# A hybrid decoder layer on eight cores: the last memory output in a buffer of its own, small operations and loads ahead of half-panel casts, two memory groups filled later

## The chip, the cores and the metric

The kernel runs as one program on the 8 cores of one Trainium2 chip. Each core works on its own 256 of the 2048 tokens and writes its own rows of the output; nothing is exchanged between cores. The metric is the device time of the slowest core, in microseconds (us). A run's time is 919.32 us in the median of the 2 runs of the kernel before (917.28 and 921.36).

## The reference

One layer over 2048 tokens of width 1024, in float32:

```python
h = rms_norm(x, norm1_g)
qa, ka, va, qh, fh, ih, gh = split(h @ w_in)        # attention 3 x 512, recurrence 4 x 512
ya = dilated window attention of 8 heads, patterns ((128, 1), (512, 4), (2048, 16)), joined by their log-sum-exp
f = lb + (1 - lb) * sigmoid(fh);  log_f = log(max(f, 1e-12));  k = (1 - lb) * sigmoid(-fh)
S_t = diag(f_t) S_{t-1} + k_t i_t^T;  o_t = S_t^T silu(qh)_t          # 4 heads of 128
yh = rms_norm(o, hg_onorm_g) * silu(gh)
x = x + concat(ya, yh) @ w_out
qm = rms_norm per head(rms_norm(x, norm2_g) @ w_mq, mq_norm_g)         # 4 heads of 256
km, vm = split(rms_norm(mem, mem_norm_g) @ w_mkv);  km = rms_norm per head(km, mk_norm_g)   # mem: 256 rows
x = x + softmax(qm km^T / 16) vm @ w_mo
x = x + square(relu(rms_norm(x, norm3_g) @ w_ff1)) @ w_ff2             # 1024 -> 4096 -> 1024
```

Each core needs context from the tokens ahead of its own (the recurrence's state, the keys and values of the windows), and it computes that context itself from the x of all tokens.

## The kernel before

**The arithmetic.** Matrix products are made in float32 accuracy from two float32r parts: of every operand there is a high part (a copy rounded to float32r, by ScalarE) and a low part (operand minus high part, by VectorE), and TensorE makes three matmuls for each product: high times high, high times low, low times high. So every weight panel that lands passes ScalarE and then VectorE before TensorE can use it.

**Three stages.** `decoder_layer` (L2637) lays out the memory and runs `project_context`, `mix` and `finish`, one behind the other, each a block with a program of its own for each engine. All order inside a stage is written out in the code; engines wait for each other on semaphores. At the end of a block all engines meet before the next begins. Buffers of the whole kernel (`ident`, `y`, `raw`) live in all three, `keep` lives through the first two, and each stage has its own.

**The projecting stage** (L150 on, names ctx_, keep_, raw). `x` and `mem` (transposed, `x_t`, and as rows, for the mean squares) are multiplied by 19 weight panels of 1024 x 512. A panel has two halves of 128 x 2048 numbers (1 MB): SyncE asks for each (`load_panel`, L347) when the raw buffer is free, ScalarE casts the high part (`high_weights`, L470), VectorE makes the low part (`low_weights`, L619). Odd panels have their half 0 in `keep_w_hi`/`keep_w_lo`. The matmuls go in slots: a slot i is one 128-row tile of x against one panel, 24 matmuls of which 12 use each half (L798), and its result is read by ScalarE from a bank of `ctx_acc`. Panel 0 is done for four tiles first (slots 0 to 3), panel 1 for the same four, and so on. A table says at which slot ScalarE and VectorE make the parts of a coming panel:

```python
for c in range(1, len(panels)):
    for half in range(2):
        split_at.setdefault(first_slot[c - 1] + half, []).append((c, half))
```

A step of ScalarE's loop over slots does, in this order: the exponent of a decay, the casts of that table, the casts and squares of coming x tiles, and the reading of the slot's bank. The exponent `key_dec` (L513) belongs to the "i" slot two steps back: it waits for VectorE/TensorE's suffix sum (`suffix_full`), and TensorE waits for it (by way of `ctx_key_dec`) at L835 to form the state. ScalarE's program ahead of the loop is: casts of x tiles 0 and 1 and of panel 0, `square(0)`, `square(1)` (row squares of x, L448), `high_part(3)`, `square(2)`, `square(3)`, `first_rstd(0)` (the reciprocal root for the first four tiles, L455 and L457); SyncE's is `load_x_t(3)`, `load_x(2)`, `load_x(3)`, `load_panel(1)`. A row tile x(2), x(3) goes into a buffer that a square has freed.

**The mixing stage** (L925 on, names mix_). Some 70 steps of attention units, with the recurrence and, as filling for TensorE, the projection of `mem` by w_mkv, in 64 triples of matmuls (`project(j)`): four memory groups of 16 triples, two results each. `fill_step(j)` (L855) says in which step triple j stands, `halves_at` and `sums_at` (L869, L875) derive from it when the weights' parts are made and when the results are normalized and written:

```python
if j < 20:
    return 7 + 2 * (j - FIRST_TRIPLES)
return j + (11 if j < 48 else 13)
```

The results (key rows e = 0 to 3, value rows e = 4 to 7) are copied by ScalarE (L1618) into `mem_out[:, e % 2]`, which is `keep["plain_out"]`, a buffer that ends with this stage, and stored to `kv_mem` (L1598, L1607) under `mem_stored[e % 2]`. At the end of the stage SyncE waits for all of these stores (L1275).

**The finishing stage** (L1856 on, names fin_). Panels of w_out (0, 1), w_mq (2, 3), w_mo, ff1 and ff2, all loaded by SyncE (L2034) into `raw`, cast by ScalarE (`high_weights`, L2133) and VectorE (`low_weights`, L2219), 128 x 2048 each half. With w_out, VectorE adds the product to x (`add`, L2242) and multiplies by the gain (`fin_xg`, L2244), TensorE turns the result (L2462) and VectorE makes its low part (`low_part`, L2226). Then queries (w_mq) with their norm (`first_q_scale` of ScalarE, `start_q_scale`/`finish_q_scale` of VectorE), scores against the memory keys `k_in` and values `v_in`, which SyncE loads from `kv_mem` (L2045, L2052), and the MLP.

The functions that the diff touches:

## Time and profile before

| what | value |
|---|---|
| median of 2 runs | 919.32 us (917.28 to 921.36) |
| profiled execution, its own time | 890.19 us |
| span of the profile (core 1, the slowest) | 888.4 us |
| spans of the 8 cores | 877.0 to 888.4 us |
| TensorE busy (matmuls) | 831.6 us, 94% |
| VectorE busy | 527.2 us, 59% |
| ScalarE busy | 445.4 us, 50% |
| GpSimd busy | 70.1 us, 8% |
| DMA | 149.85 MB, mean 169 GB/s |

The profile is of one execution, and its page is of that execution's slowest core; other cores can be asked for. Times in it are microseconds from the start of the span. Its own time and its span differ by what lies around the program. PE is TensorE, DVE is VectorE, ACT is ScalarE, POOL is GpSimd, SP is SyncE, whose work is issuing DMAs. "PEclk" is the granted clock of TensorE as a share of full speed (2.4 GHz); the other level is half of that. In a wait, the name behind the arrow is the engine, operation or DMA that came last before the waiting instruction could start. The stages run from 0 to about 404 us (projecting), to 599 us (mixing) and to the end (finishing).

### The profile page before, as it was taken

The numbers are of one execution on the slowest core, as the hardware profiler recorded it, in microseconds if no ns is written. First come the engines' busy times: TensorE is split into PE (matmuls) and PEld (weight loads), VectorE is DVE, ScalarE is ACT, GpSimd is POOL, SyncE is SP. The second block draws the span as 40 slices with busy tenths as digits, with TensorE's granted clock in tenths as the row PEclk, the third lists the DMA queues.
The fourth block names the chain that finished last, engine by engine and source line by source line (L and its number), as shares of the span: only waits on it lengthen the run. The fifth ranks groups of instructions, "written<-read, shape, count | busy, mean of one in ns | idle before, by whom it ended". The sixth has DMA issues, their size and how long they took to land. (4 is left out here: it accounts for less than half of the span.)

```text
span 888.4 us, 12445 instructions; the slowest of 8 cores (877.0 to 888.4 us)
## 1 busy us (share of the span) xinstructions
PE 831.6 (94%) x4570; PEld 696.1 (78%) x4570; DVE 527.2 (59%) x948; ACT 445.4 (50%) x742; POOL 70.1 (8%) x89
## 2 busy tenths in 40 slices
PE   4889999899999999999979899979889999999998
PEld 3668988788888888888868666767767898989896
DVE  5485655634774376726466779566566674646462
ACT  3664454446654566554335554654564464535350
POOL 0000100001100120200044053010000000000000
PEclk9989999999999999999999999998999999999999
DMA  7867257354343443224277587658442365555551
GB/s 212 242 208 231 95 176 250 120 186 168 119 168 111 171 143 142 95 96 160 100 173 205 140 235 208 162 197 303 138 174 96 111 221 190 191 190 190 190 190 48
DMA packets 44027, 149.85 MB, mean 169 GB/s; under 512 B 10304, under 2 KB 10688, under 8 KB 33856
## 3 DMA queue, kind: packets, MB, share of 16 engines
q1 hardware_dynamic: 37920, 138.05, 48.5%
q10 hardware_dynamic: 6048, 11.01, 3.3%
q8 instruction: 37, 0.61, 0.3%
q14 instruction: 22, 0.18, 0.1%
HBM read 135.90 MB, written 13.14 MB: 168 GB/s over the span
## 5 line engine op out<-in xcount | busy, mean ns | idle before, releaser
L2219 DVE TENSOR_TENSOR fin_w_lo<-raw,fin_w_hi 128x2048 fp32r<-128x2048 f32 x42 | 95.8, 2290 | 60.9 <-ACT fin_w_hi L2133 60.8
L2133 ACT ACTIVATE fin_w_hi<-raw 128x2048 fp32r<-128x2048 f32 x42 | 79.8, 1910 | 44.9 <-DMA raw<-in_w_ff 42.1
L798 PE MATMUL ctx_acc<-ctx_w_hi,keep_a_hi 128*128 128x512 f32 x208 | 84.3, 405 | 16.5 <-DVE ctx_w_lo L637 10.7
L619 DVE TENSOR_TENSOR ctx_w_lo<-raw,ctx_w_hi 128x2048 fp32r<-128x2048 f32 x27 | 61.8, 2290 | 59.2 <-ACT ctx_w_hi L470 59.2
L798 PE MATMUL ctx_acc<-ctx_w_lo,keep_a_hi 128*128 128x512 f32 x208 | 83.8, 403 | 0.0
L798 PE MATMUL ctx_acc<-ctx_w_hi,keep_a_lo 128*128 128x512 f32 x208 | 83.7, 402 | 0.0
L798 PE MATMUL ctx_acc<-ctx_w_hi,ctx_a_hi 128*128 128x512 f32 x200 | 78.1, 391 | 0.0
L798 PE MATMUL ctx_acc<-ctx_w_hi,ctx_a_lo 128*128 128x512 f32 x200 | 78.1, 390 | 0.0
L798 PE MATMUL ctx_acc<-ctx_w_lo,ctx_a_hi 128*128 128x512 f32 x200 | 78.0, 390 | 0.0
L2507 PE MATMUL fin_acc<-fin_a_hi,fin_w_lo 128*128 128x256 f32 x240 | 67.9, 283 | 0.0
L2507 PE MATMUL fin_acc<-fin_a_lo,fin_w_hi 128*128 128x256 f32 x240 | 67.9, 283 | 0.0
L2507 PE MATMUL fin_acc<-fin_a_hi,fin_w_hi 128*128 128x256 f32 x240 | 67.9, 283 | 0.0
L798 PEld LDWEIGHTS ctx_acc<-ctx_w_hi,keep_a_hi 128*128 128x128 f32 x208 | 39.8, 192 | 27.9 <-DVE ctx_w_lo L637 11.4
L441 POOL TENSOR_TENSOR ctx_key<-ctx_key,ctx_upper 128x512 f32<-128x512 f32 x14 | 25.1, 1791 | 348.4 <-ACT ctx_key L569 348.4
L470 ACT ACTIVATE ctx_w_hi<-raw 128x2048 fp32r<-128x2048 f32 x27 | 51.5, 1906 | 1.1 <-DMA raw<-in_w_in 1.1
L2530 PE MATMUL fin_total<-fin_w_hi,fin_u_hi 128*128 128x512 f32 x128 | 49.8, 389 | 0.0
L2530 PE MATMUL fin_total<-fin_w_lo,fin_u_hi 128*128 128x512 f32 x128 | 49.8, 389 | 0.0
L2530 PE MATMUL fin_total<-fin_w_hi,fin_u_lo 128*128 128x512 f32 x128 | 49.8, 389 | 0.0
L1654 ACT ACTIVATE mix_p_sb<-mix_p_sb,mix_o 128x192 f32<-128x192 f32 (+2 forms) x48 | 21.8, 454 | 52.3 <-DVE mix_o L1433 52.2
L798 PEld LDWEIGHTS ctx_acc<-ctx_w_hi,keep_a_lo 128*128 128x128 f32 x208 | 40.0, 192 | 9.9
L798 PEld LDWEIGHTS ctx_acc<-ctx_w_lo,keep_a_hi 128*128 128x128 f32 x208 | 39.9, 192 | 9.3
L2507 PEld LDWEIGHTS fin_acc<-fin_a_hi,fin_w_hi 128*128 128x128 f32 x240 | 46.1, 192 | 0.2
(317 smaller groups left out, 1989.3 us busy)
## 6 DMA issues: line engine op xcount, KB each, us to landing
raw<-in_w_in SPq DMA_DIRECT2D x36, 1024.0 KB, 6.0
raw<-in_w_ff SPq DMA_DIRECT2D x32, 1024.0 KB, 6.1
keep_y<-in_x_rows SPq DMA_DIRECT2D x16, 512.0 KB, 7.7
ctx_x_t<-in_x_t SPq DMA_DIRECT2D x15, 512.0 KB, 7.1
mix_m_w_raw<-in_w_mkv SPq DMA_DIRECT2D x14, 512.0 KB, 6.1
raw<-k_rows SPq DMA_DIRECT2D x23, 256.0 KB, 4.8
mix_v<-v_rows SPq DMA_DIRECT2D x20, 256.0 KB, 5.1
k_rows<-ctx_normed_out ACTq DMA_DIRECT2D x16, 256.0 KB, 2.6
```

The costliest lines, as they stand in the source:

```text
L441: pool.tensor_tensor(key[:, s.tile % RING], key[:, s.tile % RING], upper[:, HH:], ALU.mult).then_inc(key_ready, 1)
L470: act.activation(w_hi[c % 2][half], raw[:, half], ACT.Copy).then_inc(w_hi_ready[half], 1)
L619: dve.tensor_tensor(w_lo[c % 2][half], raw[:, half], w_hi[c % 2][half].bitcast(F32), ALU.subtract).then_inc(w_ready[half], 1)
L798: mm = pe.matmul(out, left, right, start=(k == 0 and j == 0), stop=(k == KT - 1 and j == 2))
L1654: act.activation(p_sb[:, x.ring, 0:x.keys], p_sb[:, x.ring, 0:x.keys], ACT.Exp, scale=-1.0, bias=o[:, HD:HD + 1], accum_out=o[:, HD + 1:HD ...
L2133: act.activation(w_hi[:, c % 2, half], raw[:, half], ACT.Copy).then_inc(w_hi_ready[half], 1)
L2219: dve.tensor_tensor(w_lo[:, c % 2, half], raw[:, half], w_hi[:, c % 2, half].bitcast(F32), ALU.subtract).then_inc(w_ready[half], 1)
L2507: mm = pe.matmul(out, left, right, start=(k == 0 and n == 0), stop=(k == KT - 1 and n == 2))
L2530: mm = pe.matmul(total[:, 2 * c + t], left, right, start=(q == 0 and k == 0 and n == 0), stop=(q == QUARTERS - 1 and k == KT - 1 and n == 2))
```

## The change

Five things are moved; nothing of the arithmetic changes.

1. **Projecting stage, start.** SyncE asks for half 0 of panel 1 right behind `load_x_t(3)`, ahead of `load_x(2)` and `load_x(3)`. ScalarE casts it behind `high_part(3)`, ahead of squares 2 and 3, and VectorE makes its low part ahead of `make_mean(0)`. VectorE's four small products with the identity (`diag`, which wait for its load) move into the loop, to step 3. Both halves of panel 2 stand one slot earlier in the table (3 and 4 in place of 4 and 5).
2. **The decay's exponent** moves from the start of step i + 2 to the end of step i + 1.
3. **`fill_step`**: triples 32 to 47 stand two steps later (j + 13 in place of j + 11), triples 48 to 63 one step later (j + 14 in place of j + 13).
4. **Border.** `plain_out` is now a list of two buffers, of which the second, `keep_late_out`, lives through the whole kernel. The store semaphores of `kv_mem` live on as well: the mixing stage waits at its end only for those of the even results, and the finishing stage's SyncE waits for the odd ones' ahead of `k_in` (key rows) and `v_in` (value rows).
5. **Finishing stage.** ScalarE's cast of panel 3's half 0 stands behind `first_q_scale(0, 0)` and `stage_q(0, 0)`; VectorE's low half of panel 2's half 0 behind `add(0, 1, 0)` and `low_part("x1", 0, 1)`, and of panel 3's half 0 behind `start_q_scale(0, 0)` and `finish_q_scale(0, 0)`.

```diff
 # project_context
-        for c in range(1, len(panels)):
+        split_at[0] = [(1, 1)]
+        for c in range(2, len(panels)):
             for half in range(2):
-                split_at.setdefault(first_slot[c - 1] + half, []).append((c, half))
+                split_at.setdefault(first_slot[c - 1] + half - (c == 2), []).append((c, half))
...
-                for half in range(2):
+                for half in range(1 if c == 1 else 0, 2):
...
             load_x_t(3)
+            for q in range(2):
+                sp.wait_ge(w0_ready[q], 1)
+            weight, column = panels[1]
+            sp.dma_start(raw[:, 0], io[f"w_{weight}"][column, :, 0]).then_inc(raw_landed[0], 16)
             load_x(2)
             load_x(3)
             load_panel(1)
...
             high_part(3)
+            high_weights(1, 0)
             square(2)
             square(3)
             first_rstd(0)
...
-                s = at(i - 2, "i")
-                if s:
...
-                    act.activation(key_dec[:, j % 2], suffix[:], ACT.Exp).then_inc(decay_ready, 1)
                 for c, half in split_at.get(i, []):
                     high_weights(c, half)
...
+                s = at(i - 1, "i")
+                if s:
...
 # fill_step
-    return j + (11 if j < 48 else 13)
+    return j + (11 if j < 32 else 13 if j < 48 else 14)
...
 # mix, SyncE at the end
-            for s in range(2):
-                sp.wait_ge(mem_stored[s], 16 * 2 * MEM_TILES)
+            sp.wait_ge(mem_stored[0], 16 * 2 * MEM_TILES)
...
 # mix, the last results
-                    act.activation(mem_out[:, e % 2], mem_acc[:, m], ACT.Copy, scale=mem_rstd[:, m:m + 1]).then_inc(mem_read, 1)
+                    act.activation(mem_out[e % 2][:], mem_acc[:, m], ACT.Copy, scale=mem_rstd[:, m:m + 1]).then_inc(mem_read, 1)
...
 # finish, SyncE
             for m in range(MEM_TILES):
+                sp.wait_ge(ahead["mem_stored"][1], 16 * MEM_TILES)
                 sp.dma_start(k_in[:, m], io["kv_mem"][m * P:(m + 1) * P, 0:D]).then_inc(const_landed, 16)
...
             for m in range(MEM_TILES):
+                sp.wait_ge(ahead["mem_stored"][1], 16 * 2 * MEM_TILES)
                 sp.dma_start(v_in[:, m], io["kv_mem"][m * P:(m + 1) * P, D:2 * D]).then_inc(mem_landed, 16)
...
 # finish, ScalarE
             read_q(0, 0)
-            high_weights(3, (0,))
             first_q_scale(0, 0)
             stage_q(0, 0)
+            high_weights(3, (0,))
             high_weights(3, (1,))
...
 # finish, VectorE
-            low_weights(2, (0,))
             add(0, 1, 0)
             low_part("x1", 0, 1)
+            low_weights(2, (0,))
             add(0, 1, 1)
...
-            low_weights(3, (0,))
             start_q_scale(0, 0)
             finish_q_scale(0, 0)
+            low_weights(3, (0,))
...
 # decoder_layer
+        late_out = sb("keep_late_out", [P, BANK])
...
-            keep["plain_out"] = mixing.enter_context(nc.sbuf_tensor("keep_plain_out", [P, 2, BANK], F32))
+            keep["plain_out"] = [mixing.enter_context(nc.sbuf_tensor("keep_plain_out", [P, BANK], F32)), late_out]
```

How the order of instructions changes, at three places. First ScalarE ahead of its loop over slots, in the kernel before; `ctx_sumsq` rows are the squares of x rows, `ctx_root` and `keep_rstd` the first reciprocal root, `keep_w_hi` half 0 and `ctx_w_hi` half 1 of panel 1, and the L556/L557 rows the reading of the first K bank:

```order
L448 ACTIVATE keep_y,ctx_sumsq<-keep_y 128x1024 x2
L463 ACTIVATE ctx_a_hi<-ctx_x_t 128x8x128
L448 ACTIVATE keep_y,ctx_sumsq<-keep_y 128x1024 x2
L455 ACTIVATE ctx_root<-ctx_mean 128x4
L457 ACTIVATE keep_rstd<-ctx_root 128x4
L470 ACTIVATE keep_w_hi<-raw 128x2048
L556 ACTIVATE ctx_squares<-ctx_acc,keep_rstd 128x512
L557 ACTIVATE ctx_z_rows<-ctx_acc,keep_rstd 128x512
L470 ACTIVATE ctx_w_hi<-raw 128x2048
```

And in the changed kernel (its line numbers are a few higher; the second `ctx_w_hi` row is panel 1's half 1 again):

```order
L453 ACTIVATE keep_y,ctx_sumsq<-keep_y 128x1024 x2
L468 ACTIVATE ctx_a_hi<-ctx_x_t 128x8x128
L475 ACTIVATE keep_w_hi<-raw 128x2048
L453 ACTIVATE keep_y,ctx_sumsq<-keep_y 128x1024 x2
L460 ACTIVATE ctx_root<-ctx_mean 128x4
L462 ACTIVATE keep_rstd<-ctx_root 128x4
L475 ACTIVATE ctx_w_hi<-raw 128x2048
L553 ACTIVATE ctx_squares<-ctx_acc,keep_rstd 128x512
L554 ACTIVATE ctx_z_rows<-ctx_acc,keep_rstd 128x512
```

The cast of half 0 has moved ahead of the two later squares, and with it the root stands behind it; half 1's cast has moved ahead of the first bank's reading.

Second ScalarE at the end of the mixing stage, before; `mix_o` is the last attention output, `mix_pt_sb` the turned probabilities, and the two L1618 rows the last two value results:

```order
L1626 ACTIVATE mix_gap<-mix_gap 128x24
L1648 ACTIVATE mix_pt_sb<-mix_pt 128x256 x2
L1618 ACTIVATE keep_plain_out<-mix_mem_acc,keep_rstd 128x512
L1640 ACTIVATE mix_o<-mix_o_acc 128x8x64
L1607 DMA kv_mem<-keep_plain_out 128x512
L1618 ACTIVATE keep_plain_out<-mix_mem_acc,keep_rstd 128x512
L1607 DMA kv_mem<-keep_plain_out 128x512
```

And after:

```order
L1633 ACTIVATE mix_gap<-mix_gap 128x24
L1655 ACTIVATE mix_pt_sb<-mix_pt 128x256 x2
L1647 ACTIVATE mix_o<-mix_o_acc 128x8x64
L1625 ACTIVATE keep_plain_out<-mix_mem_acc,keep_rstd 128x512
L1614 DMA kv_mem<-keep_plain_out 128x512
L1625 ACTIVATE keep_late_out<-mix_mem_acc,keep_rstd 128x512
L1614 DMA kv_mem<-keep_late_out 128x512
```

The attention output is now copied ahead of both results, so that copy and store of the first of them stand one row later, and the last one is stored from `keep_late_out`.

Third VectorE in the finishing stage, while the w_out panels are added, before; `fin_x` is the sum, `fin_xg` the sum times the gain, `fin_a_lo` the low part of the turned result, the first `fin_w_lo` row panel 1's half 1, the second and third panel 2's halves:

```order
L2219 TENSOR_TENSOR fin_w_lo<-raw,fin_w_hi 128x2048
L2242 TENSOR_TENSOR fin_x<-fin_acc,fin_x 128x512
L2244 TENSOR_TENSOR fin_xg<-fin_x,fin_g_rep 128x512
L2226 TENSOR_TENSOR fin_a_lo<-fin_turn,fin_a_hi 128x4x128 x2
L2219 TENSOR_TENSOR fin_w_lo<-raw,fin_w_hi 128x2048
L2242 TENSOR_TENSOR fin_x<-fin_acc,fin_x 128x512
L2244 TENSOR_TENSOR fin_xg<-fin_x,fin_g_rep 128x512
L2226 TENSOR_TENSOR fin_a_lo<-fin_turn,fin_a_hi 128x4x128
L2242 TENSOR_TENSOR fin_x<-fin_acc,fin_x 128x512
L2244 TENSOR_TENSOR fin_xg<-fin_x,fin_g_rep 128x512
L2219 TENSOR_TENSOR fin_w_lo<-raw,fin_w_hi 128x2048
```

And after:

```order
L2228 TENSOR_TENSOR fin_w_lo<-raw,fin_w_hi 128x2048
L2251 TENSOR_TENSOR fin_x<-fin_acc,fin_x 128x512
L2253 TENSOR_TENSOR fin_xg<-fin_x,fin_g_rep 128x512
L2235 TENSOR_TENSOR fin_a_lo<-fin_turn,fin_a_hi 128x4x128 x2
L2251 TENSOR_TENSOR fin_x<-fin_acc,fin_x 128x512
L2253 TENSOR_TENSOR fin_xg<-fin_x,fin_g_rep 128x512
L2235 TENSOR_TENSOR fin_a_lo<-fin_turn,fin_a_hi 128x4x128
L2228 TENSOR_TENSOR fin_w_lo<-raw,fin_w_hi 128x2048
L2251 TENSOR_TENSOR fin_x<-fin_acc,fin_x 128x512
L2253 TENSOR_TENSOR fin_xg<-fin_x,fin_g_rep 128x512
L2228 TENSOR_TENSOR fin_w_lo<-raw,fin_w_hi 128x2048
```

Panel 2's half 0 has moved behind one sum, its gained row and the low part of the turned result.

## Rows read from the trace of the kernel before

**Rows 1.** Page, part 1: busy time, share of the span, instructions
```profile
PE 831.6 (94%) x4570; PEld 696.1 (78%) x4570; DVE 527.2 (59%) x948; ACT 445.4 (50%) x742; POOL 70.1 (8%) x89
```

**Rows 2.** Cores: span and mean granted clock
```profile
core 0: 885.6 us, clock 0.983
core 1: 888.4 us, clock 0.985
```

**Rows 3.** Waits of PE, core 1: line, releaser: us in total, times, longest us
```profile
PE fin_turn L2462 <- PEq L932: 5.4, 1, 5.4
...
PE ctx_acc L798 <- DVE ctx_w_lo L619: 4.2, 2, 2.2
PE fin_turn L2462 <- DVE fin_xg L2244: 3.5, 1, 3.5
...
PE mix_mem_acc L1754 <- ACT keep_plain_out L1618: 0.6, 1, 0.6
```

**Rows 4.** Waits of PE, core 0
```profile
PE ctx_acc L798 <- DVE keep_w_lo L619: 4.5, 1, 4.5
...
PE ctx_acc L798 <- DVE ctx_w_lo L619: 3.3, 2, 1.9
```

**Rows 5.** Windows: length, busy us of each engine, PEclk, DMA share, GB/s
```profile
20.00:26.00 6.00, 5.05 (x22) 4.09 (x23) 4.01 (x4) 3.14 (x5) 0.00 (x0) 1.00 0.56 171
26.00:42.00 16.00, 11.71 (x52) 9.35 (x50) 5.43 (x12) 8.75 (x11) 0.00 (x0) 1.00 0.95 282
42.00:48.00 6.00, 5.90 (x19) 4.69 (x20) 5.21 (x12) 2.04 (x6) 0.00 (x0) 0.72 0.87 230
...
158.00:163.00 5.00, 4.51 (x13) 3.63 (x14) 3.94 (x4) 5.00 (x6) 0.00 (x0) 0.66 0.00 0
599.00:607.00 8.00, 7.28 (x25) 5.86 (x26) 6.52 (x7) 4.14 (x5) 0.00 (x0) 0.57 0.63 205
```

**Rows 6.** Timeline: start us, us, engine, line, operation [idle before <-releaser]; ACT, PE
```profile
34.96 1.92 ACT L470 ACTIVATE keep_w_hi<-raw 128x2048 fp32r<-128x2048 f32 x1 [2.12 <-DMA raw<-in_w_in]
...
39.16 1.91 ACT L470 ACTIVATE ctx_w_hi<-raw 128x2048 fp32r<-128x2048 f32 x1 [1.13 <-DMA raw<-in_w_in]
...
42.10 0.50 PE L798 MATMUL ctx_acc<-keep_w_hi,keep_a_hi 128*128 128x512 f32 x1 [4.38 <-DVE keep_w_lo L619]
...
47.28 0.21 ACT L525 ACTIVATE ctx_head_log<-ctx_head_mean 128x8 f32<-128x8 f32 x1 [2.75 <-DVE ctx_head_mean L735]
...
50.16 0.21 ACT L525 ACTIVATE ctx_head_log<-ctx_head_mean 128x8 f32<-128x8 f32 x1 [0.84 <-DVE ctx_head_mean L735]
...
52.07 1.91 ACT L470 ACTIVATE ctx_w_hi<-raw 128x2048 fp32r<-128x2048 f32 x1
```

**Rows 7.** DMA issues from 10 to 80: count, KB each, us from issue to landing
```profile
ident_sb<-in_ident SPq DMA_DIRECT2D x1, 64.0 KB, 12.7
```

**Rows 8.** Timeline near 158, ACT and PE
```profile
156.81 1.06 ACT L463 ACTIVATE ctx_a_hi<-ctx_x_t 128x1024 fp32r<-128x1024 f32 x1 [1.32 <-DVE ctx_x_t L606]
...
158.49 0.54 PE L835 MATMUL ctx_suffix<-ctx_log_hi,ctx_upto_r 128*128 128x512 f32 x1 [2.45 <-ACT ctx_key_dec L513]
```

**Rows 9.** Timeline at the border to the finishing stage
```profile
594.86 0.33 ACTq L1607 DMA_DIRECT2D kv_mem<-keep_plain_out  x1
...
595.73 0.69 DVE L1576 TENSOR_TENSOR keep_y<-mix_q 128x512 f32<-128x512 f32 x1
...
599.05 1.30 PE L2462 MATMUL fin_turn<-ident_sb,keep_y 128*128 128x128 f32 x5 [5.44 <-PEq L932]
```

**Rows 10.** Timeline in the finishing stage, DVE and PE
```profile
624.57 2.29 DVE L2219 TENSOR_TENSOR fin_w_lo<-raw,fin_w_hi 128x2048 fp32r<-128x2048 f32 x1 [1.12 <-ACT fin_w_hi L2133]
...
646.66 0.16 DVE L2260 TENSOR_SCALAR fin_q_mean<-fin_q_sumsq 128x2 f32<-128x2 f32 x1
...
647.88 1.10 PE L2543 MATMUL fin_total<-fin_k_t,fin_q_t 128*128 128x256 f32 x4 [2.59 <-issue]
...
658.35 0.41 PE L2552 MATMUL fin_total<-ident_sb,fin_p_sb 128*128 128x128 f32 x2 [1.05 <-DVE fin_pt_sb L2291]
```

More of the change, by code:

```diff
@@ L560, in _ @@
                         act.wait_ge(plain_stored[j % 2], 16 * (j // 2))
-                        act.activation(plain_out[:, j % 2], bank, ACT.Copy, scale=scale).then_inc(rows_read, 1)
+                        act.activation(plain_out[j % 2][:], bank, ACT.Copy, scale=scale).then_inc(rows_read, 1)
                         act.wait_ge(rows_read, s.read + 1)
-                        act.dma_start(destination(s), plain_out[:, j % 2]).then_inc(plain_stored[j % 2], 16)
+                        act.dma_start(destination(s), plain_out[j % 2][:]).then_inc(plain_stored[j % 2], 16)
                     elif s.kind == "f rows":
@@ L592, in _ @@
                         act.activation(keep["q"][:, :, s.head], two, ACT.Sigmoid).then_inc(sig_ready, 1)
+                s = at(i - 1, "i")
+                if s:
+                    j = s.of_kind
+                    act.wait_ge(suffix_full, j + 1)
+                    act.wait_ge(gain_full, max(j - 1, 0))
+                    functions(LOG_EXP)
+                    act.activation(key_dec[:, j % 2], suffix[:], ACT.Exp).then_inc(decay_ready, 1)
                 for n in squared_at.get(i, []):
@@ L680, in _ @@
                 gain_and_low(n)
+            low_weights(1, 0)
             dve.wait_ge(gains_landed, 32)
@@ L683, in _ @@
             make_rstd(0)
-            dve.wait_ge(ident_landed, 16)
-            dve.wait_ge(rstd_ready, 1)
-            for t in range(OWN_TILES):
-                dve.tensor_scalar(diag[:, t], ident[:], rstd[:, t:t + 1], None, ALU.mult).then_inc(diag_ready, 1)
             for i in range(NS + LAG + 1):
@@ L691, in _ @@
                     low_weights(c, half)
+                if i == RING - 1:
+                    dve.wait_ge(ident_landed, 16)
+                    dve.wait_ge(rstd_ready, 1)
+                    for t in range(OWN_TILES):
+                        dve.tensor_scalar(diag[:, t], ident[:], rstd[:, t:t + 1], None, ALU.mult).then_inc(diag_ready, 1)
                 s = at(i - 1)
@@ L1007, in mix @@
         key_squared = sem("key_squared")
-        mem_stored = [sem(f"mem_stored{s}") for s in range(2)]
+        mem_stored = ahead["mem_stored"]
         rows_landed = ahead["rows"]
@@ L1382, in memory @@
                         newton(dve, mem_chain, 4 * e, key_rstd[:, e], key_mean[:, e], mem_scratch[:])
-                        two = mem_out[:, e % 2].rearrange("p (h c) -> p h c", h=2)
+                        two = mem_out[e % 2][:].rearrange("p (h c) -> p h c", h=2)
                         dve.tensor_tensor(two, two, key_rstd[:, e].unsqueeze(2).broadcast_to([P, 2, MEM]), ALU.mult
@@ L1606, in memory @@
                         act.wait_ge(mem_read, e + 1)
-                        act.dma_start(mem_rows(e), mem_out[:, e % 2]).then_inc(mem_stored[e % 2], 16)
+                        act.dma_start(mem_rows(e), mem_out[e % 2][:]).then_inc(mem_stored[e % 2], 16)
                 for e in sums_at(s, 1):
@@ L2654, in decoder_layer @@
                      rows=[nc.alloc_semaphore(f"rows_landed{s}") for s in range(4)],
+                     mem_stored=[nc.alloc_semaphore(f"mem_stored{s}") for s in range(2)],
                      gains=nc.alloc_semaphore("gains_landed"), mask=nc.alloc_semaphore("mask_landed"), bias4=nc.alloc_semaphore("bias4_landed"),
```

8 lines of the change are left out of this document (2 added, 6 removed).

## The prediction, before the result was known

> **What bounds the kernel now.** I read the page first. TensorE is busy for 94% of the span [rows 1], so what matters is the 6% in which it stands still, and the stretches in which its clock is low. Next the cores: core 1, which has the profile, is the slowest at 888.4 us, core 0 stands at 885.6 us [rows 2]; a gain counts only if all cores near the top have it. Then the waits of the matmul engine on core 1 [rows 3] and core 0 [rows 4]. Leaving out the first weights' arrival, the reader is to see few long waits with a name on core 1: 4.4 us on the low half of panel 1, the only one that is shown below with its time, 42.10 [rows 6]; 4.2 us on panel 2's two halves, 2.5 us on the decay exponent (L513) [rows 8], 5.4 us at the border from the mixing stage to the finishing one, 3.5 us on the gained row x1 (fin_xg), 0.6 us on a memory output; and 2.6 us ahead of the first memory score [rows 10]. Last the windows [rows 5]: half clock (1.2 instead of 2.4 GHz) follows some of these waits. 6 us with a mean of 0.72 lose 6 x 0.28 = 1.7 us at 42, and the same again from 62 to 68; 5 us at 0.66 lose 1.7 us at 158; 8 us at 0.57 lose 3.4 us behind the border.
>
> The profiled execution took 890.19 us, 1.8 us more than its span; the runs shown have a median of 919.32 us, 3.3% higher. The sum is made against the execution and carried over as a ratio.
>
> **Panels 1 and 2, the early part.** The 4.38 us of wait began at 42.10 - 4.38 = 37.7; a slot is 24 matmuls, 5.6 us here (two slots from 26 to 37.7), half of it 2.8. Today panel 1's halves are asked for behind rows x(2) and x(3), and land at 34.96 and 39.16, 4.2 us apart for 1 MB [rows 6]. From 20 to 26 the DMA engines were busy for 0.56 of the time, against 0.95 from 26 to 42 [rows 5], since x(2) may only be asked for when a square has freed its buffer. The change asks for half 0 right behind x_t(3), near 21.3, in that hole of 6 x (0.95 - 0.56) = 2.3 us, of which I take 1.7. With 4.1 us per half panel and 2.0 per x row, in order and 1.7 us earlier at the end: half 0 at 29.4, x(2) 31.4, x(3) 33.4, half 1 at 37.5. That the queue lands in order rests on the identity of 64 KB, which took 12.7 us from issue to landing behind the panel [rows 7].
>
> The Trainium skill, "DMA: Bandwidth & Descriptors", section "Queues, rings and completion order", says that each DMA engine takes the descriptors of one issuing queue in ring order. The 12.7 us of that small load agree. The rule speaks against this change: the x rows are moved behind a transfer twice their size, and the first reciprocal root with them. Were the loads shared fairly instead, half 0 would come later and the root earlier.
>
> Half 0 is cast at 29.4 (1.9 us) and its low half made by 33.5 (2.2), 4 us ahead of the matmuls: the wait of 4.4 goes. Late next is half 1: 37.5 + 1.9 + 2.2 = 41.6, wanted at 37.7 + 2.8 = 40.5, so 1.1 us stay. The root comes about 2.5 us later, still before half 1's cast ends (39.4); the first K row is read then, while the matmul engine wants its bank only at slot 5, near 44. No cost. Panel 2's half 0 is cast today at 52.07, behind K rows that follow each other by 50.16 - 47.28 = 2.9 us [rows 6]; it now stands one slot earlier, behind K row 2: 39.4 + 1.3 for the first read + about 6.7 for two more = 47.4, low half by 51.6. Slots 4 and 5 end at 41.6 + 2.8 + 5.6 = 50.0: 1.6 us of wait. Half 1: low half by 55.9, behind the next row's chain, wanted at 54.4: 1.5 us. New waits 4.2 us, and I add half a low-clock stretch (0.9). Before: 4.4 + 4.2 + 2 x 1.7 = 12.0. The part is worth 12.0 - 5.1 = **6.9 us** on core 1; on core 0, 4.5 + 3.3 + 3.4 = 11.2, less 5.1 = **6.1 us**. Ends: 0 if x rows and panel only swap places, 12.0 if no new wait shows.
>
> **The decay exponent.** ScalarE is free at 156.81 - 1.32 = 155.5, then waits for and makes a cast of an x tile, and only behind it the exponent, for which the matmul engine, ready at 158.49 - 2.45 = 156.0, waits [rows 8]. Now the exponent (0.6 us) stands ahead of that cast: done at 156.1. The cast isn't later, since its own input comes at 156.8. 2.5 + 1.7 of low clock = **4.2 us** on core 1; **0** on core 0, whose view names no such wait. Ends 0 and 4.2.
>
> **Free steps in the mixing stage.** Triples 32 to 47 run two steps later, 48 to 63 one. The 0.6 us on the memory output [rows 3] have room now. But one triple more (3 matmuls, 0.7 us) stands in a stretch in which the engine is full, and VectorE's small casts move past a score or, near the end, between the two joins. I take **+0.6 us**, between -1.5 and +2.
>
> **Border.** Today the last output's store is issued at 594.86, VectorE's last write ends at 595.73 + 0.69 = 596.4, and the next stage starts at 599.05 [rows 9]. With that store out of the way VectorE ends the stage, at best 1.3 us earlier. But the next-to-last store is still waited for, and goes out a step later than it did, near 594.2: 0.7 us ahead of the last one today. I take **0.8 us**. SyncE's new waits on the odd buffer concern stores issued well before the loads behind them; what is queued there (panels 2 and 3) waits for casts anyway. Ends 0 and 1.3, and 1.7 more if a low-clock stretch less follows.
>
> **Finishing stage.** The low half at 624.57 to 626.8 stands ahead of the sum whose turn the matmul engine awaits; VectorE is free at 624.57 - 1.12 = 623.4 [rows 10]. Swapped, fin_xg is ready at 624.8 instead of 628.2, about when the half slot ends: the 3.5 us go. Late next is the low half itself: the turned part is split until 626.8, + 2.2 = 629.0, wanted at 628.3, and it delays the second sum behind it: I keep 1.3 us of new wait, net 2.2. Then q_mean ran at 646.66 behind a cast; it now needs only ScalarE's squares (about 642.8), so the 2.59 us ahead of the scores go, but panel 3's half 0 is ready at 648.1 instead of 646.7, while the matmuls that want it started at 649.0: 0.9 us net. Panel 4's first half is asked for 1.4 us later, its cast stands ahead of an exponent, and the transposition at 658.35, late by 1.05 us already [rows 10], takes half of it back: 0.4 net. Together **2.6 us**; ends 0 and 6.1 (3.5 + 2.6).
>
> **Sum.** Core 1: 6.9 + 4.2 + 0.6 + 0.8 + 2.6 = 15.1, to 873.3 us. Core 0: 6.1 + 0.6 + 0.8 + 2.6 = 10.1, to 875.5 us, now the slowest. The slowest falls by 888.4 - 875.5 = 12.9 us. 890.19 - 12.9 = 877.3 us, a ratio of 0.9855; 919.32 x 0.9855 = **906.0 us**, 1.4% faster.
>
> **Rivals.**
> *A. The waits really go.* If my new waits (4.2 early, 3.5 in the finish) and low-clock stretches don't show, core 0 gains 11.2 + 2 + 1.3 + 6.1 = 20.6 us: 890.19 - (20.6 - 2.8) = 872.4, times 1.033 = 901 us; with border and clock in its favour on all cores, 896. For it: the waits stand in few places, with a full engine between. Against: the 2.9 us per K row, behind which both halves of panel 2 stand.
> *B. The gain is handed on.* x rows behind the half panel, the score chain behind the casts, and the border nothing, since the even store is waited for as late as the odd one was; that is also the case that the longer-lived buffer doesn't do what it says. The slowest core gains 4 us: 886, so 915 us.
> *C. Slower, by the clock.* Waits of 2.5 us and, at panel 2, of about 2 were followed by half clock, 1.7 us each time [rows 3, 5]. The change turns four long waits into some ten of 0.7 to 1.6 us. If each brings the clock down, ten stretches cost 17 us against 12.9 won: 894.3, so 924 us. It decides from eight new stretches on. Against it: all the long waits of today and the time behind the border bring five such stretches (1.7, 1.7, 1.7 and 3.4 us), fewer than the new short ones would have to.
>
> **Chances.** Forecast (the slowest gains 7 to 16 us) 0.55, A 0.22, B 0.13, C 0.05; the other 0.05 is for a median at the level of the profiled execution. A measurement of this kernel can tell about 2% from no change. Faster by over 2%: A and the last, 0.27; slower by over 2%: C's far end, 0.04; within: 0.69. Range: high end just over B, 918. The low end would be A's 896; but one execution of this kernel stands 29 us under the median shown, so the changed kernel's may too, at 877: I go to 876. The likeliest case alone is 902 to 912.
>
> **What would show it.** Right: no wait of the matmul engine over 1.7 us between 30 and 70, panel 1's low halves done near 33.5 and 41.6; no wait on the exponent near 150; the next stage 2.2 to 3.0 us behind VectorE's last write; none on fin_xg; the score's wait replaced by one under 2 us on a cast. Wrong: panel 1's half 1 lands at 39 or later; panel 2's first cast waits for a DMA; a new wait over 2 us in the finish; more low-clock stretches than before; a core without the 158 us wait that doesn't gain 8 us.

## The result and the profile after

The changed kernel took 888.09 us in the median of 27 runs, the kernel before 906.45 us in the median of 26 beside them. The ratio is 0.9901, with a 95% interval of 0.9866 to 0.9936: about 1% faster. It compares only runs in the chip's faster state, and so it is not the quotient of the two medians (0.980). A second comparison (experiment 10) gave 0.9867 (0.9835 to 0.9898). In 15 of the 27 runs at least one pair of neighbouring cores showed a lower clock and set the time, as in the profile below; the 12 runs without such a pair took 878 to 885 us, 880 in the median. Of the kernel before, the 22 runs without one that stand beside experiments 1 to 4 took 888 to 895 us, 892 in the median. So part of the distance between the two ratios is the pairs': 880 against 892 is 0.987.

That profile's own execution took 890.13 us. Its cores, of which 0 and 1 are the neighbours with the lower clock, beside [rows 2]:

```profile
core 0: 888.3 us, clock 0.958
core 1: 883.6 us, clock 0.958
core 2: 873.3 us, clock 0.994
...
core 4: 878.9 us, clock 0.988
```

The same kernel's cores in the second comparison (experiment 10), in which no pair stood out:

```profile
core 0: 870.3 us, clock 0.990
core 1: 879.0 us, clock 0.988
...
core 6: 866.5 us, clock 0.993
```

The slowest undisturbed core is at 879 us in both, against 888.4: 9.4 us less. Which core it is changes between executions, so I compare stages by the median core as well. "Projecting" is the time to the first matmul of the mixing stage, "mixing" from there to the first of the finishing stage, "finishing" to the last matmul; medians over the cores without a lower clock, worked out from the timelines. (Core 1 of the kernel before ends the projecting stage at 447.3 us, and not at 404 as the overview of its profile has it.)

| kernel (undisturbed cores) | projecting | mixing | finishing |
|---|---|---|---|
| before (8) | 443.1 | 149.1 | 287.8 |
| changed (6) | 434.0 | 150.2 | 284.6 |
| changed, experiments 5 and 10 (8 and 8) | 435.2, 435.5 | 148.9, 149.4 | 284.5, 284.4 |

The gain is in the first and the last stage; the middle one stands still. How far such medians scatter is seen in the experiments below that leave a stage as it was: 442.5 to 443.9 us for projecting (experiments 2 to 4), 148.6 to 149.4 for mixing (1, 4, 6, 11 and 12), 286.6 to 288.6 for finishing (1 to 3, 6, 11 and 12).

**The early part.** The windows of core 0 that answer to those of core 1 in [rows 5] (length, busy of each engine, PEclk, DMA share, GB/s):

```profile
20.00:26.00 6.00, 4.98 (x21) 4.06 (x22) 3.59 (x4) 3.14 (x5) 0.00 (x0) 1.00 0.75 227
26.00:42.00 16.00, 14.87 (x65) 11.94 (x64) 8.14 (x11) 8.76 (x11) 0.00 (x0) 1.00 0.98 300
42.00:48.00 6.00, 6.00 (x27) 4.88 (x26) 4.48 (x15) 3.93 (x9) 0.00 (x0) 1.00 0.77 279
```

The DMA engines' share from 20 to 26 is 0.75 instead of 0.56, TensorE is busy for 14.9 of the 16 us behind it instead of 11.7, and the clock stays full where it was 0.72. No core of this execution has a half-clock stretch between 25 and 430 us; in the kernel before every core has at least one between 40 and 70. The casts and the matmuls that wait, core 0, beside [rows 6] (start us, us, engine, line, operation, idle before and its releaser):

```profile
29.88 1.92 ACT L475 ACTIVATE keep_w_hi<-raw 128x2048 fp32r<-128x2048 f32 x1 [1.83 <-DMA raw<-in_w_in]
...
33.55 1.06 ACT L453 ACTIVATE keep_y<-keep_y 128x1024 f32<-128x1024 f32 x1 [0.56 <-DMA keep_y<-in_x_rows]
...
37.38 1.92 ACT L475 ACTIVATE ctx_w_hi<-raw 128x2048 fp32r<-128x2048 f32 x1 [1.93 <-DMA raw<-in_w_in]
...
47.27 1.91 ACT L475 ACTIVATE ctx_w_hi<-raw 128x2048 fp32r<-128x2048 f32 x1
```

```profile
41.68 0.50 PE L806 MATMUL ctx_acc<-ctx_w_hi,keep_a_hi 128*128 128x512 f32 x1 [1.13 <-DVE ctx_w_lo L625]
...
51.65 0.47 PE L806 MATMUL ctx_acc<-ctx_w_hi,keep_a_hi 128*128 128x512 f32 x1 [1.36 <-DVE ctx_w_lo L625]
...
56.35 0.50 PE L806 MATMUL ctx_acc<-ctx_w_hi,keep_a_hi 128*128 128x512 f32 x1 [1.67 <-DVE ctx_w_lo L625]
```

The wait of 4.4 us on half 0 is gone, on all cores; 1.13 us on half 1 and 1.36 and 1.67 us on panel 2 are what is late next.

**The finish.** VectorE and TensorE on core 4, beside [rows 10] of core 1:

```profile
616.68 0.69 DVE L2253 TENSOR_TENSOR fin_xg<-fin_x,fin_g_rep 128x512 f32<-128x512 f32 x1
...
618.82 0.69 DVE L2235 TENSOR_TENSOR fin_a_lo<-fin_turn,fin_a_hi 128x512 fp32r<-128x512 f32 x1 [1.44 <-ACT fin_a_hi L2081]
619.43 2.28 DVE L2228 TENSOR_TENSOR fin_w_lo<-raw,fin_w_hi 128x2048 fp32r<-128x2048 f32 x1
```

```profile
621.86 0.47 PE L2516 MATMUL fin_acc<-fin_w_hi,fin_a_hi 128*128 128x512 f32 x1 [0.96 <-DVE fin_w_lo L2228]
...
638.43 0.47 PE L2516 MATMUL fin_acc<-fin_w_hi,fin_a_hi 128*128 128x512 f32 x1 [1.87 <-DVE fin_w_lo L2228]
...
648.15 0.41 PE L2561 MATMUL fin_total<-ident_sb,fin_p_sb 128*128 128x128 f32 x2 [1.61 <-DVE fin_pt_sb L2300]
```

The gained row now stands ahead of the low half, its wait (3.5 us) and the one ahead of the scores (2.6 us) are gone; the casts that were passed are waited for instead, 0.96 and 1.87 us. The last line, the wait on `fin_pt_sb`, was 0.6 or 1.0 us before and is 0.6 to 2.4 us over the cores here.

### The profile page after: what moved, and what is told of

It reads as the page before. It is cut to its first block and busy times, and to the rows that moved or that the text cites. A ratio compares the mean times of both kernels' runs of the same rounds, so it can differ in the third digit from the quotient of the medians.

```text
span 888.3 us, 12444 instructions; the slowest of 8 cores (866.7 to 888.3 us)
## 1 busy us (share of the span) xinstructions
PE 846.8 (95%) x4570; PEld 709.4 (80%) x4570; DVE 525.3 (59%) x948; ACT 446.0 (50%) x742; POOL 67.3 (8%) x89
```

## The experiments

The theory of terms is the prediction's own: each part moves the waits that were counted, and the sum is the change. Against it stood that the gain is handed on to later waits, and, once the profile of the changed kernel was seen, that the change itself brings on the pairs of cores with a low clock. Experiments 1 to 4 and 6 make one part each.

**1. The early part alone**

```diff
+        split_at[0] = [(1, 1)]
+        for c in range(2, len(panels)):
...
+                split_at.setdefault(first_slot[c - 1] + half - (c == 2), []).append((c, half))
...
             load_x_t(3)
...
+            sp.dma_start(raw[:, 0], io[f"w_{weight}"][column, :, 0]).then_inc(raw_landed[0], 16)
...
             high_part(3)
+            high_weights(1, 0)
```

(VectorE's low half and its `diag` products move along, as in the whole change.)

> Only the early loads and casts are moved (half 0 of panel 1 ahead of x rows 2 and 3, panel 2 a slot earlier); all else is as before. Theory of terms: the projecting stage ends 5.0 us earlier on the cores that had no wait on the exponent (440 to 435) and 7 us earlier on the others, the mixing and finishing stages are unchanged within 1 us in the median core; waits on panels 1 and 2 of 1.1, 1.4 and 1.7 us, no half clock from 20 to 70 us; the wait on the exponent (2.4 us) stays on about half of the cores. Time: ratio 0.993. Rival, the gain is handed on: stage end earlier by under 3 us, ratio 0.998. Rival, clock in pairs: in half of the runs two neighbouring cores show a mean clock of 0.96, 12 us longer, caused by this part; then the ratio is 1.000 or above and the other three kernels of this call show no such pairs.

Ratio 0.9933 (0.99 to 0.9966). The median core's projecting stage fell from 443.1 to 436.0; on the cores without a wait on the exponent it ended at 431.7 to 434.2, before at 437.6 to 441.7. This is the term as forecast. Nor does the early part bring on the pairs with a low clock: two of its ten runs had one, beside 9 of 31 of the kernel before. The wait on the exponent stayed on four cores, and was up to 4.31 us, on core 7:

```profile
151.23 1.06 ACT L468 ACTIVATE ctx_a_hi<-ctx_x_t 128x1024 fp32r<-128x1024 f32 x1 [1.32 <-DVE ctx_x_t L612]
152.19 0.58 ACT L519 ACTIVATE ctx_key_dec<-ctx_suffix 128x512 f32<-128x512 f32 x1
```

```profile
152.92 0.76 PE L843 MATMUL ctx_suffix<-ctx_log_hi,ctx_upto_r 128*128 128x512 f32 x1 [4.31 <-ACT ctx_key_dec L519]
```

The cast waits for its x tile, and the matmul engine, which is earlier now, waits behind it: 2.0 to 4.3 us on these four cores, 1.3 to 2.7 on four cores before. So without the exponent's move part of the early gain is handed on to this wait.

**2. The moved memory triples alone**

```diff
-    return j + (11 if j < 48 else 13)
+    return j + (11 if j < 32 else 13 if j < 48 else 14)
```

> Only the memory triples 32 to 63 are moved to later steps. Theory of terms: projecting and finishing stages unchanged; the mixing stage 0.6 us longer (-1.5 to +2) in the median of the undisturbed cores; the 0.6 to 0.8 us wait on the plain output is gone. Ratio 1.0007. Rival, clock in pairs: this part sits in the stage where two neighbouring cores stood at a clock of 0.81 for 150 us in the changed kernel; if it is the cause, such pairs (mean clock 0.96, 12 us longer) show up in about half of these runs and in none of the kernel before, ratio 1.005 to 1.01.

Ratio 1.0027 (0.9994 to 1.0061): not told from no change. The median core's mixing stage is 149.5 us against 149.1, which is no more than the scatter. Three of the ten runs had a pair with a low clock, so these triples don't bring them on either. Of the matmul engine's waits in the mixing stage, core 2 here, then core 2 of the kernel before:

```profile
PE mix_o_acc L1776 <- ACT mix_pt_sb L1648: 2.0, 2, 1.0
...
PE mix_o_acc L1776 <- issue: 0.4, 1, 0.4
```

```profile
PE mix_o_acc L1776 <- issue: 1.7, 2, 1.4
...
PE mix_mem_acc L1754 <- ACT keep_plain_out L1618: 0.8, 1, 0.8
```

The 0.8 us on the plain output went, and 1.3 us of the time with no named releaser; 2.0 us on the turned probabilities (`mix_pt_sb`) came at this line, while the core's other waits on them, 6.8 us before, came to 5.3. And the stage's end got longer, from 4.80 to 5.19 us between TensorE's last matmul and the next stage; experiments 3 and 8 show why.

**3. The late buffer alone**

```diff
+        late_out = sb("keep_late_out", [P, BANK])
...
-            for s in range(2):
-                sp.wait_ge(mem_stored[s], 16 * 2 * MEM_TILES)
+            sp.wait_ge(mem_stored[0], 16 * 2 * MEM_TILES)
```

> Only the late output buffer and its semaphores. Theory of terms: from TensorE's last matmul of the mixing stage to the first of the finishing stage 0.7 to 0.8 us less (4.8 to 4.05 on cores that start 1.97 us behind VectorE's last write), nothing else; ratio 0.999. Rival: the next-to-last store is waited for as late, 0 us, ratio 1.000. Rival, clock in pairs: no pairs at 0.96 beyond those of the kernel before.

Ratio 1.0006 (0.9986 to 1.0026): nothing to be seen in the time. In the trace (core 1) the finishing stage starts 1.53 us behind VectorE's last write, on six of eight cores; in the kernel before it was never under 1.96 us:

```profile
583.04 0.33 ACTq L1606 DMA_DIRECT2D kv_mem<-keep_late_out  x1
...
583.91 0.69 DVE L1575 TENSOR_TENSOR keep_y<-mix_q 128x512 f32<-128x512 f32 x1
...
586.13 0.87 PE L2463 MATMUL fin_turn<-ident_sb,keep_y 128*128 128x128 f32 x3 [4.33 <-PEq L932]
```

TensorE stands still for 4.33 to 4.36 us on these cores and stood still for 4.8 on most cores before: 0.5 us, and not the 0.7 to 0.8 expected. In the kernel before the last store was issued 3.55 us ahead of the next stage and landed 1.52 us ahead of it; with that store out of the way VectorE's last write, 1.53 us ahead, holds the border.

**4. The moves in the finishing stage alone**

```diff
-            low_weights(2, (0,))
             add(0, 1, 0)
             low_part("x1", 0, 1)
+            low_weights(2, (0,))
```

(and the two moves of panel 3's half 0, on ScalarE and VectorE)

> Only the three moves in the finishing stage. Theory of terms: the wait of 3.5 us on fin_xg and that of 2.6 us ahead of the scores go, two waits on fin_w_lo of 0.95 and 1.9 us come, the one on fin_pt_sb grows from 1.05 to 2.2 us: 2.1 us less, and up to 1.7 more where a half-clock stretch goes; ratio 0.997. Rival, handed on: under 1 us, ratio 0.999. Rival, clock in pairs: no pairs at 0.96 beyond those of the kernel before.

Ratio 0.9961 (0.9946 to 0.9976); median core 284.0 instead of 287.8 us. That is more than the stages that no edit touches scatter (286.6 to 288.6). The waits are as expected but for the last: on fin_pt_sb it is anything from 0.6 to 4.3 us, core by core, where it was 0.6 or 1.0.

**5. The whole change again, 6. the exponent alone, 7. all but the triples, 8. all but the late buffer**, on one chip.

> The whole change again, beside the other three kernels of this call. Theory of terms: runs without a pair of cores at 0.96 have their slowest core at 877 to 884 us, against 888 to 893 of the kernel before, ratio of these 0.987; stages in the median core: projecting 435, mixing 150, finishing 285 us. Rival, clock in pairs: if the change brings the pair state on, about half of the ten runs have a pair with mean clock 0.96 and stand at 887 to 893 us, the kernel before in this call in fewer than a fifth; if it was that chip's, both kernels have it alike here.

All seven runs of the kernel before beside these had a pair of cores at a mean clock of 0.92 to 0.96, and five of six of the changed one had one as well (down to 0.86). So the change isn't needed for the pairs; that rival falls. They also leave no ratio of undisturbed runs here. The undisturbed cores of the changed kernel are as forecast: slowest 876 to 884 us, against 884 to 891 us for the kernel before.

```diff
 # 6
-                s = at(i - 2, "i")      (start of the step)
+                s = at(i - 1, "i")      (end of the step before)
```

> Only the decay's exponent is moved. Theory of terms: the wait of 1.3 to 2.7 us near 158 goes on the cores that had it, with its half-clock stretch of 3.4 us; these cores end the projecting stage at 443 instead of 447, the others stay at 438 to 442; the slowest core gains 3 to 4 us, ratio 0.996. Rival, handed on: the time is lost again at the next cast, ratio 1.000.

Ratio 0.9887, but with an interval of 0.9723 to 1.0052 it says nothing. The stages do: the projecting stage ends at 443.0 us at the latest instead of 447.3, in the median core at 441.1 instead of 443.1, and the wait is 1.2 us at most. The exponent on core 4, now ahead of the cast that it stood behind in [rows 8]:

```profile
154.33 0.59 ACT L592 ACTIVATE ctx_key_dec<-ctx_suffix 128x512 f32<-128x512 f32 x1
155.75 1.06 ACT L463 ACTIVATE ctx_a_hi<-ctx_x_t 128x1024 fp32r<-128x1024 f32 x1 [0.83 <-DVE ctx_x_t L606]
```

The slowest core ends this stage 4.3 us earlier than in the kernel before (and 5.2 to 6.3 earlier than in experiments 2 to 4, which leave the stage as it was); the four fastest end it at 436.0 to 440.7 us, beside 437.6 to 441.7, which is nothing clear of the scatter. This is the term as forecast (4.2 and 0), from one execution.

The ratios of experiments 1 to 4 multiply to 0.993. From there to the 0.987 of the whole change about 5 us are left, which is the size of the exponent's part; the intervals are too wide for more than that.

```diff
 # 7: the whole change, but
     return j + (11 if j < 48 else 13)
```

> The whole change but for the memory triples, which stay where they were. Theory of terms: the triples alone measured 1.0027 beside the kernel before, and in that kernel the border was held by the last store (3.55 us ahead of the next stage); without them the border is 1.53 us behind VectorE's last write and the stage 0.5 to 2 us shorter than with the whole change, so this kernel is 0 to 2 us faster than the whole change, ratio to the kernel before 0.985 to 0.987. Rival: the moved triples were worth something beside the rest, and this one is 1 us slower than the whole change. Rival, clock in pairs: if these triples bring the pairs on, this kernel has them in at most one run in ten.

No run of this kernel was without a pair, so its ratio (0.9953, 0.9791 to 1.0114) can't be read, and it shows once more that the triples aren't the pairs' cause. Its four undisturbed cores have a mixing stage of 147.9 us in the median, against 148.9 and 149.4 in the whole change (experiments 5 and 10). But experiment 9, whose mixing stage is the same as this one, has 149.5 us on its four undisturbed cores. So these traces don't tell whether the moved triples gain or lose.

```diff
 # 8: the whole change, but
-            keep["plain_out"] = [mixing.enter_context(nc.sbuf_tensor("keep_plain_out", [P, BANK], F32)), late_out]
+            keep["plain_out"] = mixing.enter_context(nc.sbuf_tensor("keep_plain_out", [P, 2, BANK], F32))
```

> The whole change but for the late buffer: both outputs in the mixing stage's own, all stores waited for at its end. Theory of terms: with the triples moved the last store is issued late, and the next stage starts 3.55 us behind it: from TensorE's last matmul of the mixing stage to the finishing stage 5.2 us instead of 4.05, ratio 0.0013 above that of the whole change. Rival: the border is held by something else and is as long as with the late buffer, 4.05 us.

As expected, in the trace. Six of its eight cores start the next stage 3.54 to 3.56 us behind the last store and 5.2 us behind TensorE's last matmul (two are later still); seven of eight cores of the whole change 3.55 to 3.62 us behind the next-to-last store and 4.04 to 4.11 us behind TensorE's last matmul. Core 1 of experiment 5, the whole change:

```profile
576.47 0.33 ACTq L1614 DMA_DIRECT2D kv_mem<-keep_plain_out  x1
...
577.36 0.69 DVE L1583 TENSOR_TENSOR keep_y<-mix_q 128x512 f32<-128x512 f32 x1
577.61 0.33 ACTq L1614 DMA_DIRECT2D kv_mem<-keep_late_out  x1
...
580.02 0.87 PE L2471 MATMUL fin_turn<-ident_sb,keep_y 128*128 128x128 f32 x3 [4.04 <-PEq L940]
```

The two parts belong together. With the triples moved the last store is issued 1.64 us behind TensorE's last matmul instead of 1.24, and VectorE ends 2.1 us behind that matmul instead of 2.8, so that it no longer limits what the buffer can gain. The late buffer takes away 1.15 us (5.19 to 4.04), where alone it was worth 0.5; against the kernel before 0.76 us are left (4.80 to 4.04).

**9. Panel 2 two slots earlier, without the moved triples, and 10. the whole change beside it**

```diff
-                split_at.setdefault(first_slot[c - 1] + half - (c == 2), []).append((c, half))
+                split_at.setdefault(first_slot[c - 1] + half - 2 * (c == 2), []).append((c, half))
...
     return j + (11 if j < 48 else 13)
```

> The whole change without the moved triples, and panel 2's half casts two slots earlier instead of one (steps 2 and 3). Theory of terms: in the changed kernel panel 2's halves wait 1.4 and 1.7 us for casts that stand behind a K row each; one step earlier both low halves are ready near 48.2 and 52.2, ahead of their matmuls (50.3 and 53.1), so both waits go; 3.0 us less than without this step, stages in the median core 431, 148, 285 us; the slowest core among those without a pair at 0.96 at 872 to 876 us, ratio 0.982. Rival, handed on: the K row behind the cast comes 1.9 us later and the matmul engine waits for its bank or the next panel instead, gain under 1 us, ratio 0.985.

Ratio 0.9834 (0.9804 to 0.9863), beside 0.9867 (0.9835 to 0.9898) for the whole change: the lowest ratio here, but the intervals overlap, and this one holds what was expected (0.982) and what the rival gives (0.985). The waits on panel 2 are 0 to 1.3 us, but the cast now waits for its own load, and later waits show (core 4; ScalarE, then TensorE):

```profile
45.57 1.92 ACT L475 ACTIVATE ctx_w_hi<-raw 128x2048 fp32r<-128x2048 f32 x1 [2.48 <-DMA raw<-in_w_in]
```

```profile
54.27 0.50 PE L806 MATMUL ctx_acc<-ctx_w_hi,keep_a_hi 128*128 128x512 f32 x1 [1.28 <-DVE ctx_w_lo L625]
...
111.50 0.50 PE L806 MATMUL ctx_acc<-ctx_w_hi,keep_a_hi 128*128 128x512 f32 x1 [1.43 <-DVE ctx_w_lo L625]
...
149.80 0.47 PE L843 MATMUL ctx_suffix<-ctx_log_hi,ctx_upto_r 128*128 128x512 f32 x1 [0.99 <-ACT ctx_key_dec L598]
```

The projecting stage ends at 434.4 us in the median of four cores, and not at the 431 expected; the whole change had 434.0 to 435.5. So the trace speaks for the rival, that the gain is handed on: the cast can't start before its load has landed (2.48 us of waiting).

> The whole change, beside the kernel before and the version above on the same chip. Theory of terms: ratio 0.987 where runs have no pair at 0.96, slowest core 877 to 884 us; 4 to 5 us above the version with panel 2 two slots earlier.

The ratio is as expected (0.987). The version above is 3 us below by the two ratios (0.0033), where 4 to 5 were expected; with intervals of 5 to 6 us neither is told from the other.

**11. The early part without panel 2's slot**

```diff
-                split_at.setdefault(first_slot[c - 1] + half - (c == 2), []).append((c, half))
+                split_at.setdefault(first_slot[c - 1] + half, []).append((c, half))
```

> Only the early part, and in it panel 2's casts stay in steps 4 and 5. Theory of terms: the waits on panel 1 are as in the whole change (0 to 1.1 us), those on panel 2 are about 4 and 2 us instead of 1.4 and 1.7, and a half-clock stretch follows the longer one; the projecting stage ends 3 to 5 us later than with the shift (median core near 439). Rival: the shift is worth nothing, as the fourth K row is done by then anyway; waits of 1.4 and 1.7 us.

One execution, beside experiment 1: the median core's projecting stage ends at 440.1 instead of 436.0 us. Core 1's waits on panel 2:

```profile
53.34 0.77 PE L806 MATMUL ctx_acc<-ctx_w_hi,keep_a_hi 128*128 128x512 f32 x1 [2.92 <-DVE ctx_w_lo L625]
...
58.26 0.50 PE L806 MATMUL ctx_acc<-ctx_w_hi,keep_a_hi 128*128 128x512 f32 x1 [0.58 <-DVE ctx_w_lo L625]
```

The first is 2.9 to 4.2 us over the cores. Of the 7 us of the early part, 4 hang on two numbers in a table. All of the early part but these two numbers brings 3 us.

**12. The load's place alone**

```diff
             load_x_t(3)
...
+            sp.dma_start(raw[:, 0], io[f"w_{weight}"][column, :, 0]).then_inc(raw_landed[0], 16)
             load_x(2)
```

> Only SyncE's order is changed: half 0 of panel 1 is asked for behind x_t(3), ahead of x rows 2 and 3; the casts stay behind the squares and the root. Theory of terms (the queue lands in its order): squares and root end near 35.5, half 0 is cast from 35.5 and ready at 39.6 to 40, half 1 is cast at 38.7 and ready near 43; waits of the matmul engine of 1.9 us on half 0 and 0.5 us on half 1, against 4.4 us before; about half of the early gain. Rival (loads share the queue fairly, or order does not matter): half 0's cast starts at 34 to 35 as before behind late rows and the wait stays at 4 us.

Core 1, ScalarE and TensorE:

```profile
32.40 1.06 ACT L452 ACTIVATE keep_y<-keep_y 128x1024 f32<-128x1024 f32 x1 [3.19 <-DMA keep_y<-in_x_rows]
...
33.92 1.06 ACT L452 ACTIVATE keep_y<-keep_y 128x1024 f32<-128x1024 f32 x1 [0.38 <-DMA keep_y<-in_x_rows]
...
35.73 1.90 ACT L474 ACTIVATE keep_w_hi<-raw 128x2048 fp32r<-128x2048 f32 x1
...
38.67 1.91 ACT L474 ACTIVATE ctx_w_hi<-raw 128x2048 fp32r<-128x2048 f32 x1
```

```profile
40.75 0.50 PE L802 MATMUL ctx_acc<-keep_w_hi,keep_a_hi 128*128 128x512 f32 x1 [2.79 <-DVE keep_w_lo L623]
```

The cast of half 0 has no idle time ahead of it: the load is there, and only the squares and the root hold it. Half 1 is cast at 38.67 us by order of the program, not later. The wait is 2.8 us on this core and 0 to 3.5 over all, the stage ends at 440.1 us in the median core: 3 of the 7 us come from the load. That is also where experiment 11 ends, in which panel 1's casts are moved as well. So moving these casts adds nothing that the traces show, and the other 4 us come with panel 2's; whether panel 2's would bring them without the rest was not run.

## Why the prediction was right, and where it was not

**Forecast and measured.** The ratio 0.9855 lies below the first interval (0.9866 to 0.9936) by 0.001 and inside the second (0.9835 to 0.9898). The likeliest case held: faster, by under 2%. Rival A (waits really go) needed 872 us for the execution, B 886, C 894, the forecast 877.3; undisturbed executions of the changed kernel were at 878 to 885, 880 in the median: all of them above the forecast, and the slowest of them near B.

**The time in us missed by more than the ratio.** 906.0 was 0.9855 times 919.32. The step that failed is this last one, that the level of the two runs shown is the kernel's: with 26 runs the kernel before was at 906.45, and undisturbed at 892 (beside experiments 1 to 4). The prediction gave a chance of 0.05 to this case, and its range reached down to 876 for it; the range of its waits alone would have ended at 896, above the 888.09 measured. That the time lies in the range is owed to this allowance and not to the sum.

**Early part: right, but for the clock.** Half 0 cast at 29.4 (measured 29.88), x(3) landed at 33.4 (33.55), half 1 cast at 37.5 (37.38), low halves at 33.5 and 41.6 (34.1 and 41.6), waits of 1.1, 1.6 and 1.5 us (1.13, 1.36, 1.67). The second x row lands behind the half panel, as reckoned: the trace has its square at 33.55 us, and the half panel's cast at 29.88. The Trainium skill, "DMA: Bandwidth & Descriptors", section "Queues, rings and completion order", has each DMA engine take the descriptors of a ring in order; this trace agrees with it. The root, which this delays, cost nothing, as forecast. The half-clock stretch that I kept didn't come (PEclk 1.00 from 42 to 48 us, and no half clock up to 430). Of the signs, "no wait over 1.7 us" held in the execution shown, and elsewhere but for two cores of the whole change: 1.98 us (experiment 5) and 2.60 us (experiment 10). 6.9 us forecast, 7.1 us measured in the median core.

**Exponent: right.** 4.2 us on the cores that had the wait and 0 on the others; measured 4.3 for the slowest core, by one execution. Which cores have it changes between executions; beside the early part it would have grown (experiment 1), which the sum hadn't seen.

**Free steps: size open, one step missing.** +0.6 us forecast; the stage with the border came to -0.2 to +1.1 us against a forecast of -0.2, and the triples alone to +0.4 us in the median core's stage and to +2.4 us (-0.5 to +5.4) in the time. None of this is told from the forecast. The wait on the plain output went, as said. Not in the sum was that the last store moves with the triples, from 1.24 to 1.64 us behind TensorE's last matmul, which lengthens the border by 0.4 us.

**Border: right in size, by two halves that I had not seen.** 0.8 us forecast for the border; TensorE's last matmul to the next stage fell from 4.80 to 4.04 us. That the next-to-last store decides was right for the whole change; without the moved triples VectorE's last write decides (experiment 3). The sign given for it, a start 2.2 to 3.0 us behind VectorE's last write, missed: it is 1.95 to 2.03 us in experiment 10. That the border's worth depends on the moved triples (0.5 us alone, 1.15 with them) was not in the prediction.

**Finish: right.** 2.6 us forecast; 3.2 to 3.4 in the median core, 3.8 alone. The new waits were put at 1.3 and 1.7 us and measured 0.96 and 1.87. The transposition behind fin_pt_sb was put at a loss of 0.5 us (0.9 net became 0.4), and was anything from nothing to 3.3. With it a sign of being wrong came, a new wait over 2 us in the finish: this wait is 2.2 to 3.3 us on two to four of the eight cores in each of the three executions of the whole change. The stage gained what was forecast and more all the same; the other cores don't have it.

**Core 0 as the slowest: wrong.** The prediction compared two cores of one execution as if each kept its waits. In the next executions another core was the slowest; the fall of the slowest (9.4 us) was held to 12.9 by that comparison, while the cores' mean fell by 11 us.

## What to carry to other kernels

Where a wait of TensorE is for a cast, follow the cast's own order on its engine: four of the seven us of the early part came from two entries of a table, three from one load, by one execution each. A step that moves work to a stage's end changes what holds the border, so measure such edits together and apart. A median over eight cores of one execution moves by up to 2 us with nothing changed, so a term of 1 us isn't read from one. And a level from two runs is no base for a time: forecast a ratio, and give the base a range of its own.

## What the runs showed of the hardware that I had not expected

Two neighbouring cores (0 and 1, 2 and 3, 4 and 5, or 6 and 7) together can have a granted clock of 0.81 for 150 to 160 us, while the others have full clock. In the profile of the changed kernel this is the whole mixing stage. Windows of it, core 0 and then core 2 of the same execution:

```profile
470.00:490.00 20.00, 18.05 (x116) 16.61 (x115) 10.71 (x39) 12.17 (x41) 5.23 (x10) 0.81 0.46 128
550.00:570.00 20.00, 19.77 (x131) 14.50 (x131) 10.17 (x44) 11.40 (x35) 0.00 (x0) 0.81 0.51 141
```

```profile
470.00:490.00 20.00, 17.91 (x140) 16.07 (x138) 12.70 (x46) 11.80 (x39) 4.47 (x11) 1.00 0.57 149
550.00:570.00 20.00, 19.63 (x131) 17.21 (x127) 11.08 (x54) 14.18 (x44) 0.00 (x0) 1.00 0.85 217
```

It isn't tied to that stage. In experiments 7 and 9 it stands in the projecting stage, from 25 to 185 us, which then ends at 450 to 454 us instead of 431 to 437; one pair of experiment 7 has it in both stages. Experiment 9, core 2 and then core 0 of the same execution:

```profile
30.00:180.00 150.00, 149.27 (x673) 128.50 (x672) 90.16 (x145) 76.78 (x110) 4.02 (x2) 0.81 0.55 182
```

```profile
30.00:180.00 150.00, 146.52 (x739) 122.52 (x738) 95.65 (x154) 83.16 (x119) 4.06 (x2) 1.00 0.59 194
```

The mixing stage of 150 us became 160 to 162, and 150 us of the projecting stage hold 673 matmuls instead of 739: both less than the clock's 19%. Part of it is that waits shrink (in the mixing stage 2.6 us on the turned probabilities on core 0, 8.0 us on core 2). Part is that the matmuls themselves slow down by less: in experiment 9, between 60 and 180 us, they start 261 to 262 ns apart in the median on the four cores at 0.81, and 227 ns apart on the four at 1.00. Such pairs came on one chip in 9 of 31 runs of the kernel before (with other disturbances), on another in 7 of 7, and in both kernels; in three of the 15 disturbed runs of the changed kernel it was all four cores of a die. What sets it off stays open; all eight cores run dense matmuls at a clock of 1.00 for hundreds of microseconds in the same execution.

The Trainium skill, "TensorE: Matmul & The Clock Gate", Part 1, tells of a peak-current limiter that takes a whole die to 13/16 of the clock, which is 0.8125, once three of its cores run dense matmuls. The level agrees with the rows (0.81). The reach doesn't in the executions shown: it was two cores of a die while the other two were at 1.00, it ended at 185 us with TensorE still busy without a pause (250.0 of the 250 us from 190 on, core 2 of experiment 9), and four busy cores didn't bring it on by themselves. The measurement decides for this kernel.
